# Decayed pair products of a gated linear recurrence, cut into 64x64 halves

## What was changed

The masks of levels 32 and below, of neighbours and of the diagonal are zero between the two halves of a chunk. So these seven products are now made as two 64x64 blocks each, one in the upper and one in the lower 64 partitions of PSUM, and only 7 x 64 columns are masked. Two sums write the diagonal blocks of `pairs_sb`. The top level (64) fills one off-diagonal block whole: it is one 64x64 product into another bank, copied to `pairs_sb` by ScalarE. The other off-diagonal block is zeroed once, so `pairs_sb` holds a pair of buffers for each direction. `kend_left` now counts two for each step.

```diff
+HALF = P // 2
+NWITHIN = len(LEVELS) + 1
...
-    return both(sums), both(picks)
+
+    within = both(picks)[:, :, 1:, :]
+    return both(sums), np.concatenate([within[:, :HALF, :, :HALF], within[:, HALF:, :, HALF:]], 1)
...
-        picks_sb = front0("picks_sb", [2, 8, P])
+        picks_sb = front0("picks_sb", [2, NWITHIN, HALF])
...
-        picked = front0("picked", [8, P])
+        picked = front0("picked", [NWITHIN, HALF])
...
-        pairs_sb = front0("pairs_sb", [2, P])
+        pairs_sb = front0("pairs_sb", [2, 2, P])
...
+        halves = [(slice(0, HALF), slice(HALF, P)), (slice(HALF, P), slice(0, HALF))]
...
-                    dve.tensor_tensor(picked[:, :, :], ps[:, 4:6, :].rearrange("p a (b t) -> p (a b) t", t=P),
+                    dve.tensor_tensor(picked[:, :, :],
+                                      ps[:, 4, 0:NWITHIN * HALF].rearrange("p (l t) -> p l t", t=HALF),
                                       picks_sb[:, i // NT, :, :], ALU.mult).then_inc(pairs_left, 1)
                     dve.wait_ge(pairs_left, m0 + 1)
-                    dve.tensor_reduce(pairs_sb[:, i % 2, :], picked[:, :, :].rearrange("p l t -> p t l"), X,
-                                      ALU.add).then_inc(pairs_left, 1)
+                    for rows in halves[0]:
+                        ins = dve.tensor_reduce(pairs_sb[rows, i // NT, i % 2, rows],
+                                                picked[rows, :, :].rearrange("p l t -> p t l"), X, ALU.add)
+                    ins.then_inc(pairs_left, 1)
...
+            for d, (near, far) in enumerate(halves):
+                dve.memset(pairs_sb[far, d, :, near], 0.0)
...
                     act.activation(kend[:, i % 2, :], ps[:, 6, 0:P], ACT.Copy).then_inc(kend_left, 1)
+                    near, far = halves[i // NT]
+                    act.activation(pairs_sb[near, i // NT, i % 2, far], ps[near, 6, P:P + HALF], ACT.Copy).then_inc(kend_left, 1)
...
-                    pe.wait_ge(kend_left, h * STEPS + i + 1)
+                    pe.wait_ge(kend_left, h * 2 * STEPS + 2 * i + 2)
...
-                    ins = pe.matmul(ps[:, 7, 0:P], pairs_sb[:, i % 2, :], hi_now[:, c, :], start=i % NT == 0, stop=True)
+                    ins = pe.matmul(ps[:, 7, 0:P], pairs_sb[:, d, i % 2, :], hi_now[:, c, :], start=i % NT == 0, stop=True)
...
-                    for n in range(8):
+                    for n in range(1, 8):
                         left = ke[:, i % 2, n, :] if n < 6 else kT
                         right = qe[:, i % 3, n + 1, :] if n < 7 else qT
-                        to = ps[:, 4 + n // 4, (n % 4) * P:(n % 4 + 1) * P]
-                        ins = pe.matmul(to, left, right, start=True, stop=True)
+                        for half in halves[0]:
+                            ins = pe.matmul(ps[half, 4, (n - 1) * HALF:n * HALF], left[:, half], right[:, half],
+                                            start=True, stop=True)
                     ins.then_inc(pairs_ps, 1)
...
-                        pe.wait_ge(kend_left, h * STEPS + i)
+                        pe.wait_ge(kend_left, h * 2 * STEPS + 2 * i)
+                    near, far = halves[d]
+                    pe.matmul(ps[near, 6, P:P + HALF], ke[:, i % 2, 0, near], qe[:, i % 3, 1, far], start=True, stop=True)
                     pe.transpose(ps[:, 6, 0:P], ke[:, i % 2, 6, :], ident).then_inc(kend_ps, 1)
```

More of the change, by code:

```diff
@@ L509, in _ @@
                 sp.dma_start(part_x(j), x_tiles[:, j, :]).then_inc(x_again, 16)
-            HALF = NK // 2 * F
+            HALF_W = NK // 2 * F
             def load_gate(q, e, half):
                 tensor, at = gate_at[q]
-                sp.dma_start(tensor[:, at + half * HALF:at + (half + 1) * HALF],
-                             w_gate[e][:, half * HALF:(half + 1) * HALF]).then_inc(gate_in[q], 16)
+                sp.dma_start(tensor[:, at + half * HALF_W:at + (half + 1) * HALF_W],
+                             w_gate[e][:, half * HALF_W:(half + 1) * HALF_W]).then_inc(gate_in[q], 16)
             def load_up(q, e, half):
                 tensor, at = up_at[q]
-                sp.dma_start(tensor[:, at + half * HALF:at + (half + 1) * HALF],
-                             w_up[e][:, half * HALF:(half + 1) * HALF]).then_inc(up_in[q], 16)
+                sp.dma_start(tensor[:, at + half * HALF_W:at + (half + 1) * HALF_W],
+                             w_up[e][:, half * HALF_W:(half + 1) * HALF_W]).then_inc(up_in[q], 16)
             def load_in(q, e, half):
@@ L527, in load_down @@
                 tensor, at = down_at[q]
-                sp.dma_start(tensor[:, at:at + 2 * HALF], w_down[e]).then_inc(down_in[q], 16)
+                sp.dma_start(tensor[:, at:at + 2 * HALF_W], w_down[e]).then_inc(down_in[q], 16)
             for half in range(2):
@@ L566, in refill_whole @@
                 for (tensor, at), rows, here in ((gate_at[q], w_gate, gate_in), (up_at[q], w_up, up_in)):
-                    sp.dma_start(tensor[:, at:at + 2 * HALF], rows[e]).then_inc(here[q], 16)
+                    sp.dma_start(tensor[:, at:at + 2 * HALF_W], rows[e]).then_inc(here[q], 16)
                 sp.wait_ge(down_done, done)
@@ L1588, in head @@
                 pe.wait_ge(att_norm, h + 1)
-                pe.wait_ge(kend_left, h * STEPS + STEPS)
+                pe.wait_ge(kend_left, h * 2 * STEPS + 2 * STEPS)
                 turn_out(0, oa)
```

## The computation

```python
b = jnp.cumsum(gc, axis=2)
o_inter = jnp.einsum('bhtk,bhkv->bhtv', qc * jnp.exp(b), S)
decay = jnp.exp(jnp.where(mask[:, :, None], b[:, :, :, None, :] - b[:, :, None, :, :], -jnp.inf))
A = jnp.einsum('bhtk,bhsk,bhtsk->bhts', qc, kc, decay)
o = o_inter + jnp.einsum('bhts,bhsv->bhtv', A, vc)
```

## Baseline

| | before |
|---|---|
| median of 3 runs | 1025.06 us (1023.83 to 1025.3) |
| profiled execution, its own time | 1027.48 us |
| its span | 1025.6 us |
| TensorE busy | 887.8 us (87%) |
| VectorE busy | 466.2 us (45%) |
| ScalarE busy | 235.8 us (23%) |
| GpSimd busy | 216.8 us (21%) |
| granted TensorE clock, mean | 0.962 |

### One profiled run, no edit

How to read it: one execution, slowest core, us unless ns; L and a number is a source line. 1 busy time by engine, 2 the same in 40 slices (tenths; PEclk the granted TensorE clock), 3 DMA queues, 4 the chain that set the end, 5 groups by cost and what they waited for, 6 DMA issues and landing times.

```text
span 1025.6 us, 11693 instructions
## 1 busy us (share of the span) xinstructions
PE 887.8 (87%) x3913; PEld 450.7 (44%) x3913; DVE 466.2 (45%) x675; ACT 235.8 (23%) x505; POOL 216.8 (21%) x243
## 2 busy tenths in 40 slices
PE   5998999899988996999968888988888898877783
PEld 3444566457545663576653333333333333332331
DVE  1654698569955996498681111011111111111115
ACT  4124322532253224322211111011111111110112
POOL 1012433234231433163201111110111111011015
PEclk9999999999999998999979999899999999899996
DMA  9922020203020005400889999999999999999975
GB/s 290 360 62 59 3 81 1 82 0 82 0 82 0 0 0 170 164 1 1 335 363 382 426 425 428 424 427 428 425 428 427 427 427 427 426 429 427 428 313 198
DMA packets 69729, 252.72 MB, mean 246 GB/s; under 512 B 14368, under 2 KB 47392, under 8 KB 55872
## 3 DMA queue, kind: packets, MB, share of 16 engines
q1 hardware_dynamic: 64256, 242.17, 58.8%
q0 software_dynamic: 4864, 8.01, 2.1%
q10 hardware_dynamic: 576, 2.10, 0.5%
HBM read 244.26 MB, written 16.78 MB: 255 GB/s over the span
## 4 chain that ended last, share of the span: by engine, by line
PE 57%; DVE 15%; DMA 12%; ACT 6%; issue 6%; SPq 2%; POOL 0%; DVEq 0%; ACTq 0%; POOLq 0%
PE ps L1692 18%; DMA ring<-in_w_up 11%; PE ps L1438 10%; PE ps L1715 9%; PE ps L1447 4%; PE ps L1573 4%; DVE sg L793 4%; PE ps L1531 2%; DVE hid L1139 2%; PE ps L1703 2%; DVE square L813 2%; DVE picked L839 1%; ACT sl L1371 1%; ACT probs L1253 1%; PE ps L1486 1%
## 5 line engine op out<-in xcount | busy, mean ns | idle before, releaser
L1438 PE MATMUL ps<-w_sb,hT 128*128 128x512 f32 x512 | 231.0, 598 | 3.8 <-DMA w_sb<-in_w_in 3.0
L1692 PE MATMUL ps<-ring,xT 128*64 128x512 f32 x704 | 155.2, 593 | 8.9 <-DMA ring<-in_w_up 7.6
L1438 PEld LDWEIGHTS ps<-w_sb,hT 128*128 128x128 f32 x512 | 95.6, 191 | 116.3 <-issue 106.4
L1139 DVE SCALAR_TENSOR_TENSOR hid<-ps,wslot,sl 64x512 f32<-64x512 f32 x33 | 25.0, 756 | 224.8 <-ACT sl L1371 224.7
L704 POOL DMA_INDIRECT pair_rows<-ysb,idx_s x32 | 29.4, 919 | 387.7 <-DVE ysb L1148 387.7
L1692 PEld LDWEIGHTS ps<-ring,xT 128*64 128x64 f32 x704 | 54.6, 137 | 106.6 <-issue 105.2
L660 POOL TENSOR_TENSOR ke<-decay,turned 128x896 f32<-128x896 f32 x32 | 69.4, 2169 | 150.6 <-ACT decay L1275 150.5
L1715 PE MATMUL ps<-ring,hidT 128*64 128x512 f32 x352 | 85.2, 627 | 11.9 <-ACT hidT L1375 11.9
L1148 DVE COPY ysb<-ps 64x512 f32<-64x512 f32 x32 | 22.2, 692 | 157.9 <-PE ps L1715 157.9
L1692 PE MATMUL ps<-extra_gate,xT 128*64 128x512 f32 x176 | 77.4, 592 | 4.0 <-DMA extra_rest<-in_w_up 4.0
L1692 PE MATMUL ps<-extra_rest,xT 128*64 128x512 f32 x176 | 77.5, 593 | 0.0
(11 more groups left out here) (228 smaller groups left out, 1109.8 us busy)
## 6 DMA issues: line engine op xcount, KB each, us to landing
ring<-in_w_down SPq DMA_DIRECT2D x22, 2048.0 KB, 27.5
ring<-in_w_gate SPq DMA_DIRECT2D x18, 2048.0 KB, 26.1
ring<-in_w_up SPq DMA_DIRECT2D x18, 2048.0 KB, 31.0
extra_rest<-in_w_down SPq DMA_DIRECT2D x10, 2048.0 KB, 25.8
w_sb<-in_w_in SPq DMA_DIRECT2D x64, 256.0 KB, 4.6
extra_gate<-in_w_gate SPq DMA_DIRECT2D x8, 2048.0 KB, 24.7
extra_rest<-in_w_up SPq DMA_DIRECT2D x8, 2048.0 KB, 29.3
ring<-in_w_gate SPq DMA_DIRECT2D x8, 1024.0 KB, 9.5
```

Source lines behind the costliest of these rows:

```text
L1139: dve.scalar_tensor_tensor(hid[p][CAP:P, :], ps[CAP:P, 2 + p, :], wslot[CAP:P, p, :], sl[p][CAP:P, :], ALU.mult, ALU.mult).then_inc(hid_do ...
L1438: ins = pe.matmul(ps[:, j % 2, :], hT[:, k, j * P:(j + 1) * P], w_sb[:, (2 * k + n) * 512:(2 * k + n + 1) * 512], start=k == 0, stop=k == ...
L1692: ins = pe.matmul(ps[n * CAP:(n + 1) * CAP, 2 + p, :], xT[:, k, p * CAP:(p + 1) * CAP], tensor[:, at + k * F:at + (k + 1) * F], start=k == ...
```

## A guess before measuring

The prediction took TensorE to bound the heads' recurrence steps, VectorE close behind. Pair products at 1.2 in place of 1.78 us save 0.6 a step, 19 us over 32 steps, taken as 18: 1007 us, range 996 to 1018.

## Timing with the edit

The edit saved 1.8% of the run time.

The changed kernel took 1005.74 us, median of 4 runs (1004.7 to 1008.62), against 1024.44 us for the kernel before in the same session: a ratio of 0.9819, 95% interval 0.9806 to 0.9831. It is 18.7 us faster. The two profiled executions took 1027.48 and 1008.62 us, each some 3 us above its median. Their granted TensorE clock, the mean over the span, was 0.962 and 0.961, so the gain is not one of clock.

What follows compares the result with a forecast made beforehand.

Steps and rivals of the forecast that it cites:

- a stretch that TensorE bounds: Heads, about 120 to 485 us: where steps pack tightly, the chain of waits is TensorE alone, VectorE close behind.
- the expert matmuls: Expert stage: 512-column records take 0.215 us each against 0.429 for full-width projection, so two column halves run side by side.
- The terms of TensorE's sum: Pair products of each step: 28 records at 0.04 us, 1.1, plus 0.1 for the top block, 1.2 for 1.78 us.
- VectorE's part: Each recurrence step: masking 1.22 to about 0.55 us, sums 1.93 to 1.7 us, 0.9 us less in all.
- Nineteen us less one for other waits: Heads: 0.6 us a step gives 19 us over 32 steps; a few steps wait for other things, so 18 us.
- No loss later: Expert weight stream after the heads, DMA 0.99 busy: starts when the last head ends, so earlier gains move the end in full.
- The way to the other side: Pair products: small matmuls don't overlap, each costing 0.111 us, 1.5 us more a step, about 1070 us; chance of slower 0.06.

Runs made afterwards that it cites:

- TensorE's part alone: Kernel before with only the 64x64 pair products and top block, VectorE masking 128x1024 and ScalarE as before: 1011.43 us, ratio 0.9867.
- VectorE's part alone: Changed kernel with eight full-width 128x128 products again and no top block; VectorE still masks 448 columns, timing only: 1017.61 us, ratio 0.992.

## Review

### Why the prediction was right

- **The main cause.** TensorE's pair products got shorter, on a stretch that TensorE bounds. In each recurrence step, the section between the projection and the matmul behind the step's transpose fell by 0.56 us. From one step's transpose to the next there are seven intervals in a head; the first five are TensorE's alone in every head, and the trace shows that whole 0.56 us in each: 20 x 0.56 = 11.2 of the 18.45 us by which the expert stage starts earlier. The 64x64 products alone, with VectorE's work untouched, took the kernel from 1025.38 to 1011.43 us, 14.0 of the 18.7 us.
- **Why narrow products are cheap.** I had read from the expert matmuls that two column halves of the array run side by side. That held for short records: 28 of 64 columns took 0.81 us, 0.029 each, where 16 of 128 columns had taken 1.78. With the same records, all of one half ahead of all of the other, the section grew by 0.53 us and the kernel by 9 us. That kernel was still 10 us faster than the one before, but the shorter masking and sums gave 7.8 us by themselves. So fewer multiplications alone explain little of TensorE's gain; the pairing does most of it.
- **The terms of TensorE's sum.** I took 1.1 us for the 28 records and 0.1 for the top block. Measured were 0.81 for the records, 0.10 for the block and 0.25 (0.09 going in, 0.16 coming out) for stops between narrow and full-width matmuls, which I hadn't counted. The errors cancelled by luck: 1.16 us against 1.2. Another 0.06 us, also not counted, goes to the matmul behind the transpose, which starts 0.17 us after it and not 0.11.
- **VectorE's part.** I said that VectorE, which masks the products and sums them, must give as much or become the bound, and took 0.9 us a step. It gave 0.68: masking went from 1.22 to 0.62 us, the two sums took 2 x 0.928 = 1.86 against 1.93 and not 1.7. The step I had too simple is that TensorE bounds the whole stretch and VectorE only follows. In the sixth interval of the first three heads, behind a reciprocal of 3.34 us and with a scaling of the queries that takes 2.17 us in place of 0.28, VectorE was already the bound: 7.50 us before, 7.53 with TensorE's part alone, 6.70 with VectorE's part alone, 6.53 with both. So about 18.7 - 14.0 = 4.7 us of the gain exist only because VectorE's work (and with it a small copy on ScalarE) changed too; the trace has 3.0 of them in this interval. VectorE's part alone gave 7.8 us (6 to 10 by its interval); the two parts add to 21.8, more than 18.7, since each partly removes the wait that the other would have removed.
- **Nineteen us less one for other waits.** The total of 18 met the 18.7, but not as laid out. The trace divides its 18.45 us into 11.2 in intervals 1 to 5, 3.2 in intervals 6 and 7, and 4.1 at the first recurrence step of each head and in what lies between heads. Of the 4.1 us, 1.35 are there before the first recurrence step, the first place where the work differs: the first matmul that sums log decays starts at 113.39 us before and at 112.04 after. From 85 us to it the granted clock was 0.94 before and 1.00 after, and in three further runs of variants of the changed kernel that matmul starts at 112.95 to 113.55 us. Over the whole span the mean clock is the same, so this is a matter of where the lower clock fell. The agreement of the trace's 18.45 us with the 18 is in part luck. In the third head the seventh interval got longer, 6.48 to 6.75 us: TensorE waits 1.04 us there for the state, because VectorE is late from the interval before.
- **No loss later.** That the expert stage would pass the gain on in full held: it begins 18.45 us earlier and takes 534.7 us against 535.1. The traces of the four other runs have 531.4 to 534.8 us for this stage, so a change of some 3 us in it could not be told from one trace of each kernel.
- **The way to the other side.** Narrow records that cost as much as wide ones would have added some 50 us. The trace shows 0.029 us each, not 0.111.

### What to carry to other kernels

A block-structured mask is worth splitting on the output side: two 64-wide products into different halves of the PSUM partitions took no longer than one of them here (0.058 us for a pair of records, 0.058 for a single one), if the two stood next to each other in the program. Keep narrow matmuls together, since each passage between narrow and full width took 0.09 to 0.16 us here. Before crediting one engine with a stretch, look for the step that comes behind an extra long operation on the other one: here one interval in seven had another bound in three of the four heads, and with TensorE's part alone a quarter of the gain was missing.

### What the runs showed of the hardware that was not expected

**A stop between narrow and full-width matmuls.** 0.09 us pass before the first 64-wide record and, in the kernel without the top block, 0.16 after the last, and the profile names no other engine that TensorE waits for; in the kernel before, full-width records follow each other at 0.111 us with no such gap. The Trainium skill, TensorEngine Tiling (Array Packing), section Key Properties, says that a change of tiling mode drains TensorE. The traces agree that TensorE stops there, for 0.09 and 0.16 us; no run here shows that a drain is what fills the time.

**Matmuls of different column halves start out of program order.** With all records of the upper half ahead of those of the lower in the program, a record of the lower half started at 333.10 us and one of the upper half, which stands earlier in the program, at 333.21. The Trainium skill, TensorE: Matmul & The Clock Gate, section Part 3: Packing small matmuls — row/col tiling, has matmuls start and end strictly in program order. For starts in different column halves this trace differs, and the measurement decides; ends are modelled in the profile, so it says nothing of them.

**VectorE's saved time partly comes back.** Masking and sums lost 21.7 us of busy time, but VectorE as a whole lost 466.2 - 454.2 = 12.0. Other groups got longer: the scaling of the queries by decays from 60.3 to 61.9 us, the last step of the rotation of queries and keys (`qk<-qk,square`) from 7.5 to 9.5, and the scaling of the attention output (`oa<-oa,stat`) from 7.7 to 9.6. These three are 5.5 of the missing 9.7 us. Longer times go with GpSimd's work beside them. In the changed kernel the scaling of the queries took 1.08 us with GpSimd quiet and 2.75 us beside GpSimd's scaling of the keys:

```profile
335.23 1.08 DVE L891 TENSOR_TENSOR qe<-decay,turned 128x896 f32<-128x896 f32 x1
...
339.31 2.07 POOL L665 TENSOR_TENSOR ke<-decay,turned 128x896 f32<-128x896 f32 x1 [3.96 <-ACT decay L1285]
...
339.59 2.75 DVE L891 TENSOR_TENSOR qe<-decay,turned 128x896 f32<-128x896 f32 x1
```

The kernel before has that spread too, 1.08 to 3.00 us, so what can have changed is only how often the two meet. The scaling of the attention output started 0.7 us behind GpSimd's scaling of the keys before and took 1.93 us; in the changed kernel's first three heads it starts 0.05 to 0.06 us behind it and takes 2.57. That such overlap is the whole of the 5.5 us was not tried by a run of its own.
